# The front of a hybrid attention block as one program: banks emptied and keys normalised by VectorE, units in a new order

## The chip, the cores and the metric

One Trainium2 chip, eight cores, no exchange between them. Core 2r+e works on the 128 tokens of tile r and on half e of the output columns. Each core computes the keys and values of all 512 tokens for itself. The metric is the device time of the slowest core in microseconds (us); lower is better. Engines: TensorE (PE; PEld is its weight load), VectorE (DVE), ScalarE (ACT), GpSimd (POOL) and SyncE (SP), which issues nearly all DMAs.

## What is computed

```python
mod = silu(c) @ w_ada + b_ada
shift1, scale1, gate1, shift2, scale2, gate2 = split(mod, 6)
h = rms_norm(x, norm1_g) * (1 + scale1) + shift1
proj = h @ w_in                         # queries, keys, values, forget, gates
fq, fk, nq, k_slc, k_win = rms_norm(head by head)      # and rope for the last three
o_fox = forgetting attention(fq, fk, fv, log_sigmoid(fz))
o_nsa = compressed + selected + window attention(nq, ...)
x = x + gate1 * (concat(o_fox, o_nsa) @ w_out)
h = rms_norm(x, norm2_g) * (1 + scale2) + shift2
x = x + gate2 * (square(relu(h @ w_up)) @ w_down)
```

All is float32, x is 512 x 2048 and w_ada 2048 x 12288. What the change touches is the first three lines and the norms of the fourth, called "the front" here.

## The kernel before

**Pieces and units.** All weights come as pieces of 128x1024 float32 (512 KB), in one fixed order, `STREAM`, made by `weight_stream()`. A piece of kind "w" is one unit of work for TensorE: ScalarE makes a rounded copy (`split_hi`, L316), VectorE the rest (`split_lo`, L322), and each product is three matmuls (high by high, high by low, low by high; L407 to L409). A piece of kind "ada" is a part of w_ada: VectorE multiplies it by one column of silu(c) and adds it to an accumulator (`accumulate`, L338), and after 16 pieces, a section, TensorE sums over the partitions (`section_sums`, L395). The front has 89 units and 160 ada pieces; of the units, 56 are wide (seven blocks of eight units, 24 matmuls each, for all 512 tokens), one holds the forget and gate columns (48 matmuls) and 32 are narrow (four blocks of queries, 6 matmuls each, own tokens alone).

**Buffers.** SP loads pieces in the order of the stream, each as soon as the last user of its slot is done (`ring()`, `load_pieces`, L303). There are four slots (w_raw) and for the first 98 pieces a fifth (start_slot). Split weights have four buffers (`HL`): unit n+4 can be split once unit n is used. ScalarE and VectorE run three units ahead of TensorE (`AHEAD`), each in its written order.

**The order of the units.** The rows of h need the modulation, four column groups after four sections. So two units of each block come first (`EARLY`), their sums are kept in SBUF by ScalarE (`keep`, L557), and the other six follow, block by block: forget keys (blocks 0 and 1), their values (2, 3), selected and window keys and values (4, 5), the compressed blocks' input (6), then four query blocks (7 to 10). The ada pieces left are spread evenly up to the last four wide units.

**At the end of a block.** ScalarE copies the four banks to SBUF (`evacuate`, L756) once it has split the unit three ahead; GpSimd adds the early sum (`add`, L891); ScalarE squares, VectorE reduces by head (L817), ScalarE takes the root, VectorE the inverse, and GpSimd multiplies (L898, L927, L933). TensorE begins the next block when its banks are free. The low part of h for all groups but the first is also GpSimd's work (L515).

**Two programs.** Loading, norm and the first 20 units are one program (`phase_start`), the rest of the front another (`phase_project`); attention, output projection and MLP follow, untouched but for a count of sections.

## Time and profile before

| | |
|---|---|
| device time, three runs | median 1031.95 us (1031.67 to 1034.34) |
| profiled execution, span of the slowest core (core 5) | 1036.0 us |
| spans of the eight cores | 1019.0 to 1036.0 us |
| mean granted TensorE clock of core 5 | 0.929 |
| busy on core 5: PE, DVE, ACT, POOL | 87%, 74%, 51%, 23% |
| DMA, mean over the span | 272.99 MB, 263 GB/s |

The profile shows one execution. "Busy" is the share of the span in which an engine executes; the clock column is the share of full speed that TensorE was granted; the DMA share is the mean busy share of 16 DMA engines. All rows below are of core 5. The front ends, and attention begins, at 541.7 us of its span.

### The profile page before, as it was taken

To read this page: it belongs to the slowest core of one execution; us is meant where nothing else is said; L and a number is where in the kernel's file an instruction comes from. 1 tells how busy PE (TensorE), PEld (TensorE's weight loads), DVE (VectorE), ACT (ScalarE), POOL (GpSimd) and SP (SyncE) were. 2 spreads that over 40 slices of the span, in tenths; PEclk is the share of its full clock that TensorE was granted. 3 is DMA by queue.
4 is the path that set the end of the run, shared out by engine and by line. 5 is a ranking of instruction groups with operands and counts; after the bars stand their busy time and mean duration, and the time that the engine had idled before them with its cause. 6 is when DMAs were issued, how large, how long until landed. Compare 5 with 4: busy or idle time off the path is not lost. (4 is left out here: it accounts for less than half of the span.)

```text
span 1036.0 us, 11229 instructions; the slowest of 8 cores (1019.0 to 1036.0 us)
## 1 busy us (share of the span) xinstructions
PE 902.7 (87%) x4096; PEld 724.8 (70%) x4096; DVE 771.2 (74%) x768; ACT 531.6 (51%) x686; POOL 235.8 (23%) x145
## 2 busy tenths in 40 slices
PE   1788788999989998799878767889799999999997
PEld 1767576788778887687556555667678888877665
DVE  1677777788877766734778967668789999988776
ACT  4322553232332212225655465677678888877664
POOL 0000231222332203243218904632111111110000
PEclk9979899978787898999899999999999999999999
DMA  8979999987799998845883547579789999999995
GB/s 270 286 224 310 277 313 301 268 252 223 224 266 271 281 278 256 263 135 165 265 264 115 180 146 223 202 216 332 267 284 332 325 340 322 337 325 332 334 330 207
DMA packets 75175, 272.99 MB, mean 263 GB/s; under 512 B 8390, under 2 KB 9033, under 8 KB 74608
## 3 DMA queue, kind: packets, MB, share of 16 engines
q1 hardware_dynamic: 75024, 272.15, 83.3%
q8 instruction: 33, 0.54, 0.2%
q14 instruction: 22, 0.18, 0.1%
q0 software_dynamic: 96, 0.12, 0.0%
HBM read 271.59 MB, written 0.52 MB: 263 GB/s over the span
## 5 line engine op out<-in xcount | busy, mean ns | idle before, releaser
L316 ACT ACTIVATE w_hi<-w_raw 128x1024 fp32r<-128x1024 f32 x154 | 161.8, 1058 | 292.9 <-DMA w_raw<-in_weights 245.6
L322 DVE TENSOR_TENSOR w_lo<-w_raw,w_hi 128x1024 fp32r<-128x1024 f32 x154 | 207.5, 1361 | 107.7 <-ACT w_hi L316 106.7
L322 DVE TENSOR_TENSOR w_lo<-keys_values,w_hi 128x1024 fp32r<-128x1024 f32 x170 | 212.3, 1274 | 36.1 <-ACT w_hi L316 33.3
L338 DVE SCALAR_TENSOR_TENSOR ada_acc<-w_raw,c_col,ada_acc 128x1024 f32<-128x1024 f32 x137 | 192.9, 1408 | 37.2 <-DMA w_raw<-in_ada 29.6
L407 PE MATMUL product_bank<-w_hi,act_hi 128*128 128x512 f32 x448 | 192.8, 430 | 30.3 <-ACT keys_values L557 13.8
L316 ACT ACTIVATE w_hi<-keys_values 128x1024 fp32r<-128x1024 f32 x170 | 179.3, 1060 | 53.5 <-DMA keys_values<-in_weights 28.0
L408 PE MATMUL product_bank<-w_lo,act_hi 128*128 128x512 f32 x448 | 189.3, 423 | 0.0
L409 PE MATMUL product_bank<-w_hi,act_lo 128*128 128x512 f32 x448 | 188.8, 421 | 0.0
L407 PE MATMUL product_bank<-w_hi,o_hi 128*128 128x512 f32 x320 | 129.2, 404 | 7.8 <-DVE w_lo L322 2.7
L407 PEld LDWEIGHTS product_bank<-w_hi,act_hi 128*128 128x128 f32 x448 | 93.8, 209 | 57.4 <-DVE w_lo L322 19.4
L409 PE MATMUL product_bank<-w_hi,o_lo 128*128 128x512 f32 x320 | 125.0, 390 | 0.0
L408 PE MATMUL product_bank<-w_lo,o_hi 128*128 128x512 f32 x320 | 124.6, 390 | 0.0
L409 PEld LDWEIGHTS product_bank<-w_hi,act_lo 128*128 128x128 f32 x448 | 93.6, 209 | 20.6
L408 PEld LDWEIGHTS product_bank<-w_lo,act_hi 128*128 128x128 f32 x448 | 93.9, 210 | 18.9
L891 POOL TENSOR_TENSOR keys_values<-keys_values 128x512 f32<-128x512 f32 (+1 forms) x36 | 51.8, 1468 | 149.0 <-ACT keys_values L756 149.0
L407 PEld LDWEIGHTS product_bank<-w_hi,o_hi 128*128 128x128 f32 x320 | 60.1, 188 | 24.8 <-DVE w_lo L322 7.9
L409 PEld LDWEIGHTS product_bank<-w_hi,o_lo 128*128 128x128 f32 x320 | 60.1, 188 | 12.9
L408 PEld LDWEIGHTS product_bank<-w_lo,o_hi 128*128 128x128 f32 x320 | 60.2, 188 | 12.8 <-issue 1.2
L1793 POOL TENSOR_TENSOR relu<-relu 128x512 f32<-128x512 f32 x16 | 27.5, 1716 | 176.4 <-ACT relu L1737 176.4
L407 PE MATMUL product_bank<-w_hi,u_hi 128*128 128x512 f32 x128 | 53.5, 418 | 4.2 <-DVE w_lo L322 3.6
L408 PE MATMUL product_bank<-w_lo,u_hi 128*128 128x512 f32 x128 | 50.2, 392 | 0.0
L409 PE MATMUL product_bank<-w_hi,u_lo 128*128 128x512 f32 x128 | 50.1, 392 | 0.0
(240 smaller groups left out, 1162.1 us busy)
## 6 DMA issues: line engine op xcount, KB each, us to landing
keys_values<-in_weights SPq DMA_DIRECT2D x170, 512.0 KB, 15.7
w_raw<-in_weights SPq DMA_DIRECT2D x154, 512.0 KB, 6.0
w_raw<-in_ada SPq DMA_DIRECT2D x149, 512.0 KB, 6.2
start_slot<-in_ada SPq DMA_DIRECT2D x14, 512.0 KB, 6.8
keys_values<-in_ada SPq DMA_DIRECT2D x13, 512.0 KB, 6.8
keys_values<-in_x SPq DMA_DIRECT2D x4, 1024.0 KB, 12.2
start_slot<-in_weights SPq DMA_DIRECT2D x5, 512.0 KB, 6.8
tabs<-in_tabs SPq DMA_DIRECT2D x1, 640.0 KB, 5.7
```

The source lines that it names most:

```text
L316: nc.scalar.activation(s.w_hi[:, n % HL], s.slots[SLOT[i]], ACT.Copy).then_inc(s.w_hi_ready, 1)
L322: nc.vector.tensor_tensor(s.w_lo[:, n % HL], s.slots[SLOT[i]], s.w_hi[:, n % HL].bitcast(F32), ALU.subtract).then_inc(s.w_lo_ready, 1)
L338: nc.vector.scalar_tensor_tensor(out=s.acc[:, j % 2], in0=s.slots[SLOT[i]], scalar=c, in1=s.acc[:, j % 2], op0=ALU.mult, op1=ALU.add).then ...
L407: nc.tensor.matmul(out, a_hi, b_hi, start=start, stop=False)
L408: nc.tensor.matmul(out, a_hi, b_lo, start=False, stop=False)
L409: return nc.tensor.matmul(out, a_lo, b_hi, start=False, stop=stop)
L891: op = nc.gpsimd.tensor_tensor(kst[:, m, :] if b < 2 else early, kst[:, m, c], early, ALU.add)
L1793: nc.gpsimd.tensor_tensor(v, v, v, ALU.mult).then_inc(sq_done, 1)
```

## The change

1. `phase_start` and `phase_project` become `phase_front`, one program with one order per engine.
2. The first section of the modulation (16 pieces) is laid out as two halves of eight pieces, each for two column groups of h instead of four; VectorE works on each such piece in two instructions of 512 columns. Unit 0 needs the first half alone. Eight more slots (`ACT_SLOTS`, in the space of h that is written later) take pieces 6 to 13, so that 13 pieces are issued before any is used.
3. `EARLY` becomes 2, 2, 2, 4, 4, 4, 4: 22 early units instead of 14. The blocks end in a new order (`FINISHED`): two of the query blocks, 16 narrow units, stand behind block 2.
4. The ada pieces are spread over wide units alone, and up to two units before the end of the last wide block. The fifth slot is kept for 105 pieces instead of 98.
5. VectorE adds a bank and its early sum in one instruction from PSUM (L849 of the new kernel) in place of ScalarE's copy and GpSimd's add; it normalises keys and queries (L866, L872, L875) and makes the low part of h (L840), all GpSimd's before. ScalarE squares 128 columns at a time and sums in the same instruction, so VectorE's reduction is gone.
6. x is transposed column group by column group through three banks, in between the first sections and unit 0.

```diff
-EARLY = 2
-SECOND = EARLY * B_Q
-UNIT_Z = SECOND + 8 - EARLY
...
+EARLY = (2, 2, 2, 4, 4, 4, 4)
+FQ_FIRST = B_Q + 2
+FINISHED = ((0, 1, 2, FQ_FIRST, FQ_FIRST + 1, 3, 4, 5, 6, B_Q, B_Q + 1))
...
+def unit_order():
+
+    out = [(b, u) for b in range(B_Q) for u in range(EARLY[b])]
+    for b in FINISHED:
+        out += [(b, u) for u in units_of(b)] + ([Z] if b == 0 else [])
+    return out
+
...
-    paced = range(AHEAD, SECOND + 2 * (ADA1 - 2))
-    ada1 = [("ada", a) for a in range(PER, PER * ADA1)]
-    for i, n in enumerate(paced):
-        out += ada1[i * len(ada1) // len(paced):(i + 1) * len(ada1) // len(paced)] + [("w", n)]
...
+    out = [("ada", a) for a in range(8)] + [("w", 0)] + [("ada", a) for a in range(8, PER)] + [("w", 1), ("w", 2)]
+    first = UNIT[3, 0] + 2
+    second, third = range(PER, 2 * PER), range(2 * PER, PER * ADA1)
+    for i, n in enumerate(range(3, first)):
+        out += [("ada", second[x]) for x in range(i * PER // (first - 3), (i + 1) * PER // (first - 3))] + [("w", n)]
+    for i, n in enumerate(range(first, SECOND)):
+        lo, hi = i * len(third) // (SECOND - first), (i + 1) * len(third) // (SECOND - first)
+        out += [("ada", third[x]) for x in range(lo, hi)] + [("w", n)]
     left = [("ada", a) for a in range(PER * ADA1, POOL_FIRST)]
...
-    first, last = paced[-1] + 1, unit_in(B_Q, 0)
...
+    wide = [n for n in range(SECOND, UNIT[B_Q, 0] - 2) if n == UNIT_Z or ORDER[n][0] < B_Q]
     given = 0
-    for n in range(first, UNIT_END):
+    for n in range(SECOND, UNIT_END):
+        if n in wide:
+            due = len(left) * (wide.index(n) + 1) // len(wide)
+            out += left[given:due]
+            given = due
...
+ACT_SLOTS = range(START_SLOT + 1, START_SLOT + 9)
+START_END = PLACE["w", UNIT_Z - 2] + 1
...
+        if i < R + 1 + len(ACT_SLOTS):
+            active = (*active, *ACT_SLOTS)
...
+    if q < HALF_SECTIONS:
+        for kk in range(2):
+            c = s.c_col[:, 3, 2 * (a % 8) + kk:2 * (a % 8) + kk + 1]
+            piece, acc = s.slots[SLOT[i]][:, kk * 512:(kk + 1) * 512], s.acc[:, q % 2, kk * 512:(kk + 1) * 512]
+            if a % 8 == 0:
+                op = nc.vector.tensor_scalar(acc, piece, c, None, ALU.mult)
+            else:
+                op = nc.vector.scalar_tensor_tensor(out=acc, in0=piece, scalar=c, in1=acc, op0=ALU.mult, op1=ALU.add)
...
+def await_start(pe, s, b, u, m):
+
+    if b >= B_Q:
+        pe.wait_ge(*{B_Q: (s.bank_free[0], B_Q), B_Q + 1: (s.bank_free[1], B_Q), FQ_FIRST: (s.gates_ready, 1),
+                     FQ_FIRST + 1: (s.bank_free[3], B_FV + 1)}[b])
+    elif u == 0:
+        if b:
+            pe.wait_ge(s.bank_kept[m], b)
+    elif b == 0:
+        pe.wait_ge(s.bank_kept[m], B_Q)
+    else:
+        pe.wait_ge(s.bank_free[m], b)
+        if b == B_FV + 1 and m == 3:
+            pe.wait_ge(s.q_copied, 2)
+
...
+            def squares(b, first, last):
+                i0 = SQUARES_BEFORE[b]
+                for i in range(first, last):
+                    if b >= B_Q:
+                        act.wait_ge(s.q_copied, (FQ_FIRST, FQ_FIRST + 1, B_Q, B_Q + 1).index(b) + 1)
+                    else:
+                        act.wait_ge(s.bank_free[i // 4 if b < 2 else i // 2], b + 1)
+                    if i0 + i >= 8:
+                        act.wait_ge(squared, i0 + i - 7)
+                    nc.scalar.activation(sq[:, (i0 + i) % 8, :], norm_source(b, i), ACT.Square,
+                                         accum_out=st[:, NORM[b][0], 0, i:i + 1]).then_inc(squared, 1)
...
+            turn_x(0)
+            turn_x(1)
+            pe.wait_ge(ones_set, 1)
+            section_sums(nc, pe, s, 0)
+            turn_x(2)
+            project_unit(nc, pe, s, 0, 0)
+            turn_x(3)
+            pe.wait_ge(x_turned_read, 4 * TM - 1)
+            keep_warm(nc, s, s.mb[1], 12)
+            section_sums(nc, pe, s, 1)
+            keep_warm(nc, s, s.mb[1], 6)
...
+            def first_keys(q):
+
+                dve.wait_ge(mod_ready, q + 1)
+                dve.wait_ge(x_turned_read, 4)
+                for k in (2 * q, 2 * q + 1):
+                    nc.vector.tensor_scalar(xT[0][:, k, :], xT[0][:, k, :], s.mod[:, 0, k:k + 1], s.mod[:, 1, k:k + 1],
+                                            ALU.mult, ALU.add).then_inc(mod_first, 1)
+                low_of(2 * q, 2 * q + 2)
+
+            def low_of(first, last):
...
+            def evacuate(b, m):
+
+                if b == 1 and m == 0:
+                    dve.wait_ge(turned, 4)
+                await_bank(dve, s, b, 7, m)
+                for c, kept in result_of(s, b, m):
+                    op = nc.vector.tensor_tensor(kst[:, m, :] if b < 2 else kept, s.gb[m][:, c], kept, ALU.add)
+                op.then_inc(s.bank_free[m], 1)
...
+            def normalise(b, first, last):
+
+                if b < 2:
+                    for m in range(first // 4, last // 4):
+                        v = kst[:, m, :].rearrange("p (h d) -> p h d", h=4)
+                        nc.vector.tensor_tensor(v, v, st[:, NORM[b][0], 3, 4 * m:4 * m + 4].unsqueeze(2).broadcast_to([P, 4, HD]),
+                                                ALU.mult).then_inc(normed, 1)
+                    return
+                for i in range(first, last):
+                    v, r = norm_source(b, i), st[:, NORM[b][0], 3, i:i + 1]
+                    if b >= FQ_FIRST:
+                        nc.vector.tensor_scalar(v, v, r, None, ALU.mult).then_inc(normed, 1)
+                    else:
+                        row = {B_SLC: 1, B_WIN: 2}.get(b, 0)
+                        nc.vector.scalar_tensor_tensor(out=v, in0=v, scalar=r, in1=s.gain_bc[:, row, :], op0=ALU.mult,
+                                                       op1=ALU.mult).then_inc(normed, 1)
...
+            vector_stream(nc, dve, s, 4, behind(0))
+            modulation(0)
+            first_keys(0)
+            vector_stream(nc, dve, s, behind(0), PLACE["ada", PER - 1] + 1)
+            modulation(1)
...
+                closing = b if n >= SECOND and u == 7 and b < B_Q else None
+                for i in range(first, last):
+                    vector_stream(nc, dve, s, i, i + 1)
+                    if i == first:
+                        past = ended(n, 1) if n > SECOND else None
...
+                        past = ended(n, 4) if n > SECOND else None
+                        if past in NORM:
+                            inverse(past)
+                            normalise(past, 0, NORM[past][1] if past >= B_Q else NORM[past][1] // 2)
+                        past = ended(n, 5) if n > SECOND else None
+                        if past in NORM and past < B_Q:
+                            normalise(past, NORM[past][1] // 2, NORM[past][1])
+                    if closing is not None and i - first < 3:
+                        evacuate(closing, i - first)
+                if closing is not None:
+                    for m in range(min(last - first, 3), 3):
+                        evacuate(closing, m)
...
-            def add(b):
-
-                for m in range(4):
-                    pool.wait_ge(s.bank_free[m], b + 1)
-                    for c, early in result_of(s, b, m):
-                        op = nc.gpsimd.tensor_tensor(kst[:, m, :] if b < 2 else early, kst[:, m, c], early, ALU.add)
-                    op.then_inc(added, 1)
-
-            def normalise(b):
-                pool.wait_ge(rstd, NORM[b][0] + 1)
-                for m in range(TM):
-                    v = kst[:, m, :].rearrange("p (h d) -> p h d", h=4)
-                    nc.gpsimd.tensor_tensor(v, v, st[:, NORM[b][0], 3, 4 * m:4 * m + 4].unsqueeze(2).broadcast_to([P, 4, HD]),
-                                            ALU.mult).then_inc(normed, 1)
-
```

**The order on VectorE, at the first units.** L335 and L338 of the old kernel are the ada pieces and L322 the low part of a unit; in the new one they are L354, L356, L361, L363 and L335. L638 to L655 (new L819 to L840) are the modulation and the first columns of h. Before:

```order
L638 TENSOR_TENSOR mod<-misc_bank,cols 128x4
L639 TENSOR_TENSOR mod<-misc_bank,cols 128x4
L643 SCALAR_TENSOR_TENSOR mod<-mod,cols 128x4
L651 TENSOR_SCALAR keys_values<-keys_values,mod 128x512 x4
L655 TENSOR_TENSOR act_lo<-keys_values,act_hi 128x512 x4
L322 TENSOR_TENSOR w_lo<-w_raw,w_hi 128x1024 x2
L335 TENSOR_SCALAR ada_acc<-start_slot,c_col 128x1024
L338 SCALAR_TENSOR_TENSOR ada_acc<-w_raw,c_col,ada_acc 128x1024 x2
L322 TENSOR_TENSOR w_lo<-w_raw,w_hi 128x1024
L338 SCALAR_TENSOR_TENSOR ada_acc<-w_raw,c_col,ada_acc 128x1024
```

Now, from the low part of unit 0 on:

```order
L335 TENSOR_TENSOR w_lo<-act_slots_49,w_hi 128x1024
L819 TENSOR_TENSOR mod<-misc_bank,cols 128x2
L820 TENSOR_TENSOR mod<-misc_bank,cols 128x2
L824 SCALAR_TENSOR_TENSOR mod<-mod,cols 128x2
L833 TENSOR_SCALAR keys_values<-keys_values,mod 128x512 x2
L840 TENSOR_TENSOR act_lo<-keys_values,act_hi 128x512 x2
L354 TENSOR_SCALAR ada_acc<-act_slots_50,c_col 128x512 x2
L356 SCALAR_TENSOR_TENSOR ada_acc<-act_slots_50,c_col,ada_acc 128x512 x6
L356 SCALAR_TENSOR_TENSOR ada_acc<-w_raw,c_col,ada_acc 128x512 x8
L819 TENSOR_TENSOR mod<-misc_bank,cols 128x2
L820 TENSOR_TENSOR mod<-misc_bank,cols 128x2
L824 SCALAR_TENSOR_TENSOR mod<-mod,cols 128x2
```

The work on the first columns of h stands twice, for two columns each, and eight ada pieces (16 instructions) have moved behind its first half.

**The order on VectorE, where block 3 closes** (forget values; the unit three ahead is split meanwhile). L368 (new L393) reads a late section. Before:

```order
L322 TENSOR_TENSOR w_lo<-w_raw,w_hi 128x1024
L338 SCALAR_TENSOR_TENSOR ada_acc<-w_raw,c_col,ada_acc 128x1024 x3
L322 TENSOR_TENSOR w_lo<-w_raw,w_hi 128x1024
L335 TENSOR_SCALAR ada_acc<-w_raw,c_col 128x1024
L338 SCALAR_TENSOR_TENSOR ada_acc<-w_raw,c_col,ada_acc 128x1024
L322 TENSOR_TENSOR w_lo<-w_raw,w_hi 128x1024
L338 SCALAR_TENSOR_TENSOR ada_acc<-w_raw,c_col,ada_acc 128x1024 x3
L322 TENSOR_TENSOR w_lo<-w_raw,w_hi 128x1024
```

Now; L858 and L872 normalise a query block, L849 empties a bank:

```order
L858 RECIPROCAL front_work<-front_work 128x4
L872 TENSOR_SCALAR keys_values<-keys_values,front_work 128x128 x4
L849 TENSOR_TENSOR keys_values<-product_bank,keys_values 128x512
L363 SCALAR_TENSOR_TENSOR ada_acc<-w_raw,c_col,ada_acc 128x1024
L849 TENSOR_TENSOR keys_values<-product_bank,keys_values 128x512
L363 SCALAR_TENSOR_TENSOR ada_acc<-w_raw,c_col,ada_acc 128x1024
L849 TENSOR_TENSOR keys_values<-product_bank,keys_values 128x512
L335 TENSOR_TENSOR w_lo<-w_raw,w_hi 128x1024
L363 SCALAR_TENSOR_TENSOR ada_acc<-w_raw,c_col,ada_acc 128x1024
L849 TENSOR_TENSOR keys_values<-product_bank,keys_values 128x512
L363 SCALAR_TENSOR_TENSOR ada_acc<-w_raw,c_col,ada_acc 128x1024 x2
```

Four adds from PSUM stand between pieces now, the last behind the low part of the unit three ahead. Before, ScalarE's four copies stood behind its split of that unit.

**The order on VectorE, at the last wide units** (the end of block 6). L817, L821 and L825 (new L854, L858) are statistics of a norm. Before:

```order
L322 TENSOR_TENSOR w_lo<-w_raw,w_hi 128x1024
L338 SCALAR_TENSOR_TENSOR ada_acc<-w_raw,c_col,ada_acc 128x1024 x2
L322 TENSOR_TENSOR w_lo<-w_raw,w_hi 128x1024 x3
L817 TENSOR_REDUCE proj_stats<-proj_sq 128x4 x2
L821 TENSOR_SCALAR proj_stats<-proj_stats 128x8
L322 TENSOR_TENSOR w_lo<-w_raw,w_hi 128x1024
L825 RECIPROCAL proj_stats<-proj_stats 128x8
L322 TENSOR_TENSOR w_lo<-w_raw,w_hi 128x1024 x13
```

Now:

```order
L363 SCALAR_TENSOR_TENSOR ada_acc<-w_raw,c_col,ada_acc 128x1024 x3
L335 TENSOR_TENSOR w_lo<-w_raw,w_hi 128x1024
L363 SCALAR_TENSOR_TENSOR ada_acc<-w_raw,c_col,ada_acc 128x1024
L854 TENSOR_SCALAR front_work<-front_work 128x8
L363 SCALAR_TENSOR_TENSOR ada_acc<-w_raw,c_col,ada_acc 128x1024 x2
L335 TENSOR_TENSOR w_lo<-w_raw,w_hi 128x1024 x2
L858 RECIPROCAL front_work<-front_work 128x8
L875 SCALAR_TENSOR_TENSOR keys_values<-keys_values,front_work,gain_bc 128x128 x4
L849 TENSOR_TENSOR keys_values<-product_bank,keys_values 128x256 x6
L335 TENSOR_TENSOR w_lo<-w_raw,w_hi 128x1024
L849 TENSOR_TENSOR keys_values<-product_bank,keys_values 128x256 x2
```

Before, the ada pieces end here five units (w_lo) ahead of the first query unit; now they go on until two units before it.

## Rows read from the trace of the kernel before

**Rows 1.** Windows: us; busy PE, PEld, DVE, ACT, POOL; clock; DMA share; GB/s.

```profile
53.00:75.00 22.00, 19.99 (x76) 16.73 (x76) 15.68 (x22) 5.15 (x7) 0.00 (x0) 0.71 0.66 207
75.00:200.00 125.00, 107.40 (x468) 87.43 (x469) 93.21 (x79) 49.59 (x78) 22.88 (x12) 0.95 0.95 297
200.00:300.00 100.00, 96.58 (x384) 79.94 (x383) 81.17 (x76) 31.11 (x42) 32.84 (x19) 0.80 0.81 237
300.00:438.00 138.00, 125.52 (x513) 104.13 (x511) 97.75 (x80) 29.54 (x38) 28.60 (x18) 0.85 0.92 271
438.00:476.00 38.00, 36.00 (x150) 29.61 (x151) 11.40 (x12) 13.24 (x19) 15.71 (x14) 0.91 0.43 136
476.00:542.00 66.00, 52.45 (x216) 39.33 (x215) 46.39 (x47) 38.33 (x45) 16.12 (x13) 0.93 0.81 249
700.00:1036.00 336.00, 317.59 (x1393) 250.09 (x1391) 285.32 (x257) 246.92 (x268) 36.27 (x19) 0.99 0.95 313
```

**Rows 2.** DMA issues of SP from 75 to 200 us: count, size, median us to landing.

```profile
w_raw<-in_ada SPq DMA_DIRECT2D x43, 512.0 KB, 6.5
w_raw<-in_weights SPq DMA_DIRECT2D x14, 512.0 KB, 6.7
start_slot<-in_ada SPq DMA_DIRECT2D x9, 512.0 KB, 6.2
start_slot<-in_weights SPq DMA_DIRECT2D x4, 512.0 KB, 6.6
```

**Rows 3.** DMA issues of SP from 300 to 438 us.

```profile
w_raw<-in_ada SPq DMA_DIRECT2D x50, 512.0 KB, 5.9
w_raw<-in_weights SPq DMA_DIRECT2D x21, 512.0 KB, 5.4
```

**Rows 4.** DMA issues of SP from 476 to 537 us.

```profile
w_raw<-in_weights SPq DMA_DIRECT2D x31, 512.0 KB, 5.4
```

**Rows 5.** Timeline of ScalarE: start, duration, operation, idle before; units 4, 24, 53, 91.

```profile
75.16 1.06 ACT L316 ACTIVATE w_hi<-w_raw 128x1024 fp32r<-128x1024 f32 x1 [7.82 <-DMA w_raw<-in_weights]
...
217.47 1.06 ACT L316 ACTIVATE w_hi<-w_raw 128x1024 fp32r<-128x1024 f32 x1 [7.25 <-DMA w_raw<-in_weights]
...
438.31 1.06 ACT L316 ACTIVATE w_hi<-w_raw 128x1024 fp32r<-128x1024 f32 x1 [3.10 <-DMA w_raw<-in_weights]
439.28 2.04 ACT L756 ACTIVATE keys_values<-product_bank 128x512 f32<-128x512 f32 x4
...
536.21 1.06 ACT L316 ACTIVATE w_hi<-w_raw 128x1024 fp32r<-128x1024 f32 x1 [0.68 <-DMA w_raw<-in_weights]
```

**Rows 6.** Timeline of TensorE: block 6 begins, attention begins.

```profile
440.00 0.76 PE L407 MATMUL product_bank<-act_hi,w_hi 128*128 128x512 f32 x1 [6.42 <-ACT keys_values L756]
...
541.71 0.66 PE L1165 MATMUL misc_bank<-base_consts,keys_values 128*128 128x128 f32 x2 [4.04 <-PEq L669]
```

**Rows 7.** Timeline of ScalarE in block 6: two units in a row.

```profile
458.78 1.06 ACT L316 ACTIVATE w_hi<-w_raw 128x1024 fp32r<-128x1024 f32 x1 [4.28 <-PE product_bank L409]
464.22 1.06 ACT L316 ACTIVATE w_hi<-w_raw 128x1024 fp32r<-128x1024 f32 x1 [4.38 <-PE product_bank L409]
```

**Rows 8.** Timeline at 60 us: unit 0 begins, units 1 and 2, the next issue.

```profile
60.29 0.80 PE L407 MATMUL product_bank<-w_hi,act_hi 128*128 128x512 f32 x1 [0.98 <-DVE act_lo L655]
61.35 2.35 DVE L322 TENSOR_TENSOR w_lo<-w_raw,w_hi 128x1024 fp32r<-128x1024 f32 x2
62.60 0.33 SPq L303 DMA_DIRECT2D w_raw<-in_weights  x1
```

**Rows 9.** Line L338 on VectorE from 200 to 438 us: min/median/max ns.

```profile
L338 DVE SCALAR_TENSOR_TENSOR ada_acc<-w_raw,c_col,ada_acc x81: 1175/1285/3255, 200.4 to 437.8; 128x1024 f32<-128x1024 f32 x81
```

**Rows 10.** VectorE instruction that reads a product bank, whole span.

```profile
L1607 DVE TENSOR_TENSOR out_gated<-product_bank,gate_bc x4: 684/684/684, 703.4 to 734.5; 128x512 f32<-128x512 f32 x4
```

**Rows 11.** Timeline near 420 us: GpSimd and VectorE.

```profile
419.19 2.90 POOL L927 TENSOR_TENSOR keys_values<-keys_values,proj_stats 128x1024 f32<-128x1024 f32 x1 [14.37 <-DVE proj_stats L825]
420.48 6.05 DVE L338 SCALAR_TENSOR_TENSOR ada_acc<-w_raw,c_col,ada_acc 128x1024 f32<-128x1024 f32 x2
```

727 lines of the change are left out of this document (342 added, 385 removed).

## The prediction

> **What bounds the kernel now.** I read the windows of the slowest core first, then SP's issues, then the timelines at the places where a stage turns.
>
> The windows [rows 1] show three kinds of stretch. From 700 us the DMA share is 0.95 at 313 GB/s: there the bytes set the time. In the front they nearly do so from 75 to 200 us (0.95, 297 GB/s) and from 300 to 438 us (0.92, 271 GB/s). But from 200 to 300 us the share is 0.81 (237 GB/s), from 438 to 476 us 0.43 (136 GB/s), and from 476 to 542 us 0.81. TensorE is busy for 36.0 of 38 us in the second of these: block 6 has no ada pieces left in its last units, so SP has almost nothing to load, and then come 32 narrow units in which a piece feeds only 6 matmuls. TensorE and the DMA take turns being the bound. Over the front (to 541.7 us) the two fill each other's time badly.
>
> The pace of a piece follows from SP's issues. With five slots it is 70 pieces in 125 us, 1.786 us each [rows 2]; with four slots and mixed pieces 71 in 138 us, 1.944 us [rows 3]; with four slots and narrow units 31 in 61 us, 1.97 us [rows 4]. A wide unit takes TensorE 5.44 us, start to start [rows 7]. A wide unit with three ada pieces is four pieces, 7.8 us by the DMA: while the pieces are mixed, the DMA is the longer one, even if TensorE takes 5.44/0.80 = 6.8 us at the mean clock of 0.80 (1 is its level of 2.4 GHz) that was granted from 200 to 300 us [rows 1].
>
> The front's landmarks [rows 5, 6]: unit 4 (the 27th piece) is split at 75.2 us, unit 24 (the 106th) at 217.5, unit 53 at 438.3, the last one that the front splits, unit 91 (the 252nd), at 536.2, and attention begins at 541.7. From unit 24 on that is 2.18 us for each piece, though no kind of piece needs more than 1.97.
>
> **The change part by part.** The sum is made for core 5 with its span of 1036.0 us. The median of the runs is 1031.95, so 4.05 is taken off at the end.
>
> *Up to unit 4: nothing (75.2).* Thirteen pieces in advance and half sections bring unit 0 forward, but the next stall stays. Before, TensorE begins unit 0 at 60.3 us, and SP issues unit 3 at 62.6, when VectorE has made the low part of unit 1 at 61.35 [rows 8]. Now VectorE works on ada pieces 8 to 15 only behind the first half's columns of h, and the low part of unit 1 stands behind the second half's. By my estimate the first half ends near 44 us (before, all of it ended at 60.3, and eight of 16 pieces at some 1.8 us each land later than what it needs now), eight pieces at 1.285 [rows 9] end near 55, and the sum, the modulation and two columns near 62. So the slot for unit 3 comes free within a microsecond or two of where it did, and the DMA share of 0.66 from 53 to 75 us [rows 1] is not mended. Bounds: 7 us better (the lost third of 22 us given back whole), 3 us worse. TensorE is one unit ahead, which hides it from keep and bank waits but moves no transfer.
>
> *Five slots up to the 105th piece.* 78 pieces at 1.786 are 139.3 us: 214.5. The pace is taken over because the mix of this stretch is 3.5 pieces for a unit, 6.3 us against TensorE's 5.44.
>
> *The other 146 pieces.* 111 belong to wide units and the forget unit, at 1.944: 215.8. 35 are narrow or behind the end of the wide ones, at 1.97: 69.0. Sum 284.8, so 499.3.
>
> *The last two wide units* have no ada pieces. TensorE needs 2 x 5.44, the DMA 2 x 1.97, and the split of a unit waits for the unit four before it: 6.9 us in which the slots are full. This is what is left of the 38 us stretch at 136 GB/s.
>
> *Banks emptied by VectorE.* It reads a product bank in 0.684 us [rows 10]. Seven blocks close, with four adds each. Three stand between pieces, where a piece waits for the DMA anyway; one is counted at each: 7 x 0.684 = 4.8. In return TensorE waits less at a block's begin. Before, block 6 waited 6.42 us for ScalarE [rows 6], which copied at 439.28 only once unit 53, three ahead, had landed and was split at 438.31 [rows 5]; now the first add stands one piece behind the low part of the unit two ahead. It comes some three pieces earlier, about 5.8 us a block. I give nothing for it: where the DMA is the bound, TensorE has this time to spare (7.8 against 5.44). It is cover, and if it were gone, the six later boundaries would cost up to 5.8 each.
>
> *Norms by VectorE, squares by ScalarE.* Behind the last unit a copy, squares, a root, an inverse and a product stand in one row, 5.5 us before (536.2 to 541.7). GpSimd's product becomes four short ones, the square four short ones: 5.5 again, within 1 us.
>
> *GpSimd falls silent.* Line L338 takes 1.285 us in the median and up to 3.255 [rows 9]. Near 420 us GpSimd begins a long product at 419.19, and the two ada pieces that VectorE begins at 420.48 take 6.05 us instead of 2.57 [rows 11]. This goes. I count nothing, as the pace of [rows 3] is that of the DMA, but it is what pays for VectorE's new work. The Trainium skill says it as a rule (SBUF — State Buffer, section on SBUF's two separate sides): VectorE with two SBUF inputs and GpSimd take a shared port pair in turn, as an exclusive lock, and the loser fully blocks. The trace agrees. Against the change speaks another line of the Trainium skill (Advanced Engine Details and Errata, The Read-Write Bubble): ScalarE is closer to PSUM, VectorE to SBUF. By it, emptying banks on VectorE is the wrong way round; the rows give 0.684 us against ScalarE's 0.51 (four copies in 2.04), 28 x 0.17 = 4.8 us in all and off the path, so the sum would hardly differ by the one or the other.
>
> Sum: 75.2 + 139.3 + 284.8 + 6.9 + 4.8 + 5.5 = 516.5 us for the begin of attention, against 541.7: 25.2 us earlier. What follows is untouched, and its long part moves at the pace of its bytes from whenever it begins. 1031.95 - 25.2 = 1007.
>
> **The rivals.**
>
> *A. VectorE is the bound in the middle (1022).* From the 106th piece to the end of block 2 stand 55 pieces: 41 ada at 1.285, 14 units at about 1.2 [rows 8], 12 adds, 8 products and 4 low parts at 0.684, 86 us of 106.9, 80%, and the forget chain is not in it. VectorE never had a larger share in the front than 0.81, in the window from 200 to 300 us, and there the DMA moved 237 GB/s. If its short waits for ScalarE and TensorE make that the limit, a piece takes 1.944 x 271/237 = 2.22 us: 55 x 0.28 = 15 us lost. For: the share. Against: GpSimd was busy there for 33 us and slowed it.
>
> *B. The slower side (1038).* The adds wait in VectorE's order for TensorE's last unit of a block, and behind them stand the pieces whose slots SP needs. If TensorE lags by more than three units at each closing, in both stretches of wide units (55 and 57 pieces), the pace of 2.22 us holds for 112 pieces: 31 us, 1007 + 31 = 1038. It decides from 25.2/112 = 0.22 us a piece, or 3.6 us at each of seven closings. For: the clock was 0.80 for 100 us, and TensorE lags there. Against: even at 0.80 a unit is 6.8 us against 7.8.
>
> *C. The full pace (977).* If the four slots were slow because VectorE released them late (GpSimd's lock, 2.18 us on the whole), the mixed pieces may take 1.786 as with five: 111 x 0.158 = 17.5, and neither the 6.9 nor the 4.8 shows: 29 us more. Against: the narrow units, with no ada pieces at all, took 1.97.
>
> *D. Nothing arrives (1032).* The gain is made and lost again behind the front. Little speaks for it: nothing there waits for a fixed time.
>
> **How the numbers follow.** Forecast 0.50, A 0.18, C 0.14, B 0.12, D 0.06. Faster by over 0.3% (3 us, about what a measurement tells from no change): 0.50 + 0.18 + 0.14 = 0.82; within it 0.06; slower 0.12. The forecast's own range is 995 to 1016 (7 better or 3 worse at the start, 6 us either way for the pace). The range goes from 982, which leaves out most of C, to 1035, which leaves out B: 8 in 10 are in it.
>
> **What would show it.** Unit 4 split near 75 us; the 105th piece near 214; the DMA share at 0.9 or more in every window from 75 to about 440 us, with no stretch under 200 GB/s but a short one at the last wide units; the two query blocks in the middle at 1.97 us a piece; VectorE's line for ada pieces at 1.285 with no long ones; TensorE's waits at a block's begin under 6 us; attention near 516. I would be wrong if VectorE's adds wait for TensorE by more than 3.6 us a closing, if SP's pace in the middle is 2.2 us a piece, or if the start stalls longer than before.

## The result, and the profile after

The changed kernel took 1054.98 us in the median (1050.99 to 1057.57, four runs) against 1031.81 (1021.74 to 1034.34): 1.0237 times the time before, interval 1.0155 to 1.0319. In a second comparison it took 1043.29, 1.0113 (1.0013 to 1.0213). It is slower both times, where 1007 was forecast with a range up to 1035. Both comparisons are outside the range. Medians and ranges of times in this document are of all executions, while the ratios and their intervals leave out those in a slower state, in which the cores of one die show a lower granted clock and the time is some per cent longer.

All rows of after in this section are of core 1, its slowest (span 1049.2 us). Its landmarks against those that the prediction set:

| | predicted | measured | longer by |
|---|---|---|---|
| unit 4 is split | 75.2 | 77.3 | +2.1 |
| to unit 26 (five slots end, 105 pieces) | 139.3 | 154.2 | +14.9 |
| to unit 40 (55 mixed pieces) | 106.9 | 109.1 | +2.2 |
| to unit 56 (16 pieces of the middle query blocks) | 31.5 | 48.5 | +17.0 |
| to unit 72 (57 mixed pieces) | 110.8 | 107.7 | -3.1 |
| to unit 76 (end of the wide units) | 14.8 | 26.9 | +12.1 |
| to unit 91 | 29.6 | 29.0 | -0.6 |
| attention begins | 516.5 | 557.8 | +41.3 |

The predicted stretches are pieces times pace, the one to unit 76 with the 6.9 us for the full slots; the tail and the adds, 10.3 predicted, took 5.1. The rows add up to the last line within 2 us, which is the one piece that the cut into stretches counts twice. Three rows carry all of it. Behind the front nothing was lost on this core: from the begin of attention to the end of the span 491.4 us here, 494.3 before (1036.0 less the 541.7 of [rows 6]). Cores 4 and 5, which end almost as late (1048.6 and 1049.1), need 503.1 and 500.5 there, 11 and 6 us more than in the kernel before: their granted clock is 0.81 from 800 to 900 us, where it is 1.00 on core 1 here and on the same two cores before.

The timeline of ScalarE in after, with the splits that mark these stretches (start, duration, operation, idle before it and what ended it), answers to [rows 5]:

```profile
77.33 1.06 ACT L329 ACTIVATE w_hi<-w_raw 128x1024 fp32r<-128x1024 f32 x1 [6.33 <-DMA w_raw<-in_weights]
...
231.50 1.06 ACT L329 ACTIVATE w_hi<-w_raw 128x1024 fp32r<-128x1024 f32 x1 [6.93 <-DMA w_raw<-in_weights]
...
340.62 1.06 ACT L329 ACTIVATE w_hi<-w_raw 128x1024 fp32r<-128x1024 f32 x1 [3.92 <-DMA w_raw<-in_weights]
...
344.19 1.06 ACT L329 ACTIVATE w_hi<-w_raw 128x1024 fp32r<-128x1024 f32 x1 [0.98 <-PE product_bank L441]
350.49 1.06 ACT L329 ACTIVATE w_hi<-w_raw 128x1024 fp32r<-128x1024 f32 x1 [5.24 <-PE product_bank L441]
356.80 1.06 ACT L329 ACTIVATE w_hi<-w_raw 128x1024 fp32r<-128x1024 f32 x1 [5.24 <-PE product_bank L441]
...
364.72 1.06 ACT L329 ACTIVATE w_hi<-w_raw 128x1024 fp32r<-128x1024 f32 x1
...
389.16 1.06 ACT L329 ACTIVATE w_hi<-w_raw 128x1024 fp32r<-128x1024 f32 x1 [1.16 <-DMA w_raw<-in_weights]
...
496.86 1.06 ACT L329 ACTIVATE w_hi<-w_raw 128x1024 fp32r<-128x1024 f32 x1 [0.19 <-DMA w_raw<-in_weights]
...
507.44 1.06 ACT L329 ACTIVATE w_hi<-w_raw 128x1024 fp32r<-128x1024 f32 x1 [6.17 <-PE product_bank L441]
...
512.88 1.06 ACT L329 ACTIVATE w_hi<-w_raw 128x1024 fp32r<-128x1024 f32 x1 [3.21 <-PE product_bank L441]
...
518.32 1.06 ACT L329 ACTIVATE w_hi<-w_raw 128x1024 fp32r<-128x1024 f32 x1 [2.80 <-PE product_bank L441]
...
523.76 1.06 ACT L329 ACTIVATE w_hi<-w_raw 128x1024 fp32r<-128x1024 f32 x1 [4.38 <-PE product_bank L441]
...
552.73 1.06 ACT L329 ACTIVATE w_hi<-w_raw 128x1024 fp32r<-128x1024 f32 x1 [1.91 <-DMA w_raw<-in_weights]
```

Look at 344, 350 and 357 us. These are the narrow units 41 to 43 (unit 44 is the one at 364.72), yet their splits come 6.3 us apart, and what ends each wait is TensorE and no longer the DMA. From 507 to 524 us the same is seen at units 73 to 76. A split of unit n needs the buffer of unit n-4, and that is still a wide one. In between stands no ada piece, so SP has nothing to load. The windows of after (columns as in [rows 1]) show what the DMA does meanwhile:

```profile
53.00:75.00 22.00, 19.15 (x122) 16.98 (x120) 15.45 (x23) 7.95 (x12) 0.00 (x0) 0.96 0.69 205
75.00:200.00 125.00, 117.58 (x446) 98.06 (x446) 82.95 (x78) 41.79 (x63) 0.00 (x0) 0.76 0.85 266
...
200.00:300.00 100.00, 96.68 (x394) 80.22 (x393) 73.94 (x76) 31.81 (x65) 0.00 (x0) 0.87 0.90 269
300.00:345.00 45.00, 40.05 (x153) 32.44 (x152) 32.00 (x37) 14.59 (x44) 1.72 (x3) 0.74 0.85 255
345.00:365.00 20.00, 20.00 (x82) 16.77 (x81) 8.32 (x11) 3.81 (x6) 0.00 (x0) 0.81 0.32 111
365.00:385.00 20.00, 18.91 (x77) 15.47 (x75) 12.62 (x11) 13.80 (x22) 0.00 (x0) 0.81 0.69 198
385.00:405.00 20.00, 7.37 (x26) 4.97 (x24) 13.77 (x18) 4.26 (x5) 0.00 (x0) 0.70 0.93 279
...
500.00:510.00 10.00, 9.98 (x37) 8.09 (x38) 5.27 (x12) 3.50 (x17) 0.00 (x0) 0.83 0.33 117
510.00:520.00 10.00, 10.00 (x46) 8.29 (x45) 1.89 (x3) 2.33 (x3) 0.00 (x0) 1.00 0.30 105
520.00:558.00 38.00, 30.23 (x141) 23.40 (x140) 27.24 (x44) 20.27 (x37) 1.07 (x6) 1.00 0.71 227
```

The one stretch of before at 136 GB/s [rows 1] has become two: 345 to 365 us at 111 GB/s, and 500 to 520 at 117 and 105. In both TensorE is busy throughout. From 385 to 405 us it is the other way round: the DMA moves 279 GB/s and TensorE works 7.37 us of 20, because the narrow units are used up and it stands ahead of a section sum whose ada pieces are only now coming. And the first long stretch, 75 to 200 us, moved 266 GB/s where before it was 297: TensorE is busy 117.58 of 125 us there at a clock of 0.76, against 107.40 at 0.95.

The waits of TensorE from 60 to 560 us (total, times, longest), and two of the prediction's suspects, VectorE's line of adds (duration min/median/max in ns, then what it waited for) and its line of ada pieces:

```profile
PE misc_bank L427 <- DVE ada_acc L363: 24.7, 4, 17.1
PE product_bank L439 <- DVE keys_values L849: 12.4, 5, 5.0
...
L849 DVE TENSOR_TENSOR keys_values<-product_bank,keys_values x36: 408/678/692, 256.8 to 526.0; 128x512 f32<-128x512 f32 x20, 128x256 f32<-128x256 f32 x16
...
  PE misc_bank L765: 4.0, 1
  PE product_bank L441: 1.1, 2
...
L363 DVE SCALAR_TENSOR_TENSOR ada_acc<-w_raw,c_col,ada_acc x123: 1178/1283/1289, 67.1 to 493.1; 128x1024 f32<-128x1024 f32 x123
```

L427 is the section sum; the wait of 17.1 us is the one behind the middle query blocks. VectorE's adds waited for TensorE's products 1.1 us in all, and once 4.0 us for its transposes of keys (L765): 5.1 us, where rival B needed 3.6 us at each of seven closings. Its mechanism is there, at a fifth of the size. An ada piece takes 1.283 us and never more than 1.289, where before there were some of 3.255 [rows 9].

### The profile page after: what moved, and what is told of

Its sections match the earlier page's. It is cut to its first block and busy times, and to the rows that moved or that the text cites. A ratio compares the mean times of both kernels' runs of the same rounds, so it can differ in the third digit from the quotient of the medians.

```text
span 1049.2 us, 11307 instructions; the slowest of 8 cores (1025.9 to 1049.2 us)
## 1 busy us (share of the span) xinstructions
PE 919.4 (88%) x4084; PEld 740.0 (71%) x4084; DVE 767.9 (73%) x859; ACT 526.7 (50%) x769; POOL 122.5 (12%) x79
## 5 line engine op out<-in xcount | busy, mean ns | idle before, releaser
L329 ACT ACTIVATE w_hi<-w_raw 128x1024 fp32r<-128x1024 f32 x152 | 159.4, 1058 | 283.8 <-DMA w_raw<-in_weights 245.8
L335 DVE TENSOR_TENSOR w_lo<-w_raw,w_hi 128x1024 fp32r<-128x1024 f32 x152 | 196.1, 1304 | 116.2 <-ACT w_hi L329 115.2
L335 DVE TENSOR_TENSOR w_lo<-keys_values,w_hi 128x1024 fp32r<-128x1024 f32 x170 | 212.5, 1275 | 35.3 <-ACT w_hi L329 32.6
L439 PE MATMUL product_bank<-w_hi,act_hi 128*128 128x512 f32 x432 | 190.5, 441 | 24.3 <-DVE w_lo L335 10.5
L440 PE MATMUL product_bank<-w_lo,act_hi 128*128 128x512 f32 x432 | 186.9, 433 | 0.0
L441 PE MATMUL product_bank<-w_hi,act_lo 128*128 128x512 f32 x432 | 186.7, 432 | 0.0
L363 DVE SCALAR_TENSOR_TENSOR ada_acc<-w_raw,c_col,ada_acc 128x1024 f32<-128x1024 f32 x123 | 157.5, 1281 | 27.9 <-DMA w_raw<-in_ada 23.6
L427 PE MATMUL misc_bank<-ones,ada_acc 128*128 128x1 f32 x144 | 24.1, 297 | 24.7 <-DVE ada_acc L363 24.7
```

The lines of the kernel that those rows point to most:

```text
L329: nc.scalar.activation(s.w_hi[:, n % HL], s.slots[SLOT[i]], ACT.Copy).then_inc(s.w_hi_ready, 1)
L335: nc.vector.tensor_tensor(s.w_lo[:, n % HL], s.slots[SLOT[i]], s.w_hi[:, n % HL].bitcast(F32), ALU.subtract).then_inc(s.w_lo_ready, 1)
L363: nc.vector.scalar_tensor_tensor(out=s.acc[:, q % 2], in0=s.slots[SLOT[i]], scalar=c, in1=s.acc[:, q % 2], op0=ALU.mult, op1=ALU.add).then ...
L427: mm = nc.tensor.matmul(s.mb[2][:, 8 * j + t:8 * j + t + 1], acc[:, t * P:(t + 1) * P], s.ones[:, 0:1], start=True, stop=True)
L439: nc.tensor.matmul(out, a_hi, b_hi, start=start, stop=False)
L440: nc.tensor.matmul(out, a_hi, b_lo, start=False, stop=False)
```

## Experiments

Twelve kernels ran in three sets, each set with the kernel before beside it on one chip. Two theories were set against each other at first, and two came with the second set:

- **Theory 1, the keeps.** ScalarE keeps an early sum (L643) ahead of a split and waits for TensorE there: 27.8 us, 16 times, from 75 to 235 us. This holds up the splits in the five-slot stage.
- **Theory 2, the places of the ada pieces.** A change from wide to narrow units stops the stream, because the pieces stand with the wrong units; it holds at both such places, and in the kernel before at its one.
- **Theory 3, the early units.** Four early units of each later block are too dense for TensorE in the five-slot stage.
- **Theory 4, the sums.** TensorE waits ahead of a section sum for VectorE's last ada piece; one unit later it would not.

**The changed kernel again (after_again).**

> The changed kernel once more, as the measure for the others beside it. Expected: 1.5% to 3% above the kernel before, the front's end (attention begins) some 15 us later than before on the slowest core, unit 26 split near 231 us, 49 us for the 16 query pieces in the middle (units 41 to 56), 27 us from unit 72 to unit 76.

Measured 1043.29 us, 1.0113 (1.0013 to 1.0213), less than the 1.5% that were expected at least: on its slowest core, core 2, attention begins at 547.9 us, 6 us behind before and not 15. The stretch at the middle query blocks took 43.3 us there instead of 49, and from unit 72 to unit 76 it took 27.0. This is what the versions of the changed kernel below are held against.

**The keeps one unit later (keep_late).**

```diff
-                early = n < SECOND and u == EARLY[b] - 1
-                if early:
-                    for m in range(3):
-                        keep(b, m)
+                before = ORDER[n - 1] if 1 <= n <= SECOND else None
+                if before is not None and before[1] == EARLY[before[0]] - 1:
+                    for m in range(4):
+                        keep(before[0], m)
...
-                if early:
-                    keep(b, 3)
```

> One edit to the changed kernel: ScalarE keeps a block's early sum one unit later, as before the change, behind the split of the unit three ahead instead of ahead of it. Theory 1 (ScalarE waits for TensorE ahead of that split, so slots fill and the DMA stops at the ends of the early blocks): unit 26 is split at 216 to 221 us instead of 231, no 10 us stretch between 80 and 230 us under 200 GB/s, the whole 9 to 14 us faster than the changed kernel. Rival (TensorE, at a clock near 0.81 from 110 us on and with 22 early units, is the bound there): unit 26 stays at 229 to 233 us and the time the same within 3 us.

Measured 1040.55, 1.0074 (1.0028 to 1.0121). That is 0.4% under after_again, inside both intervals. The waits of ScalarE on core 5, the slowest, from 75 to 235 us:

```profile
ACT w_hi L329 <- PE product_bank L441: 49.6, 11, 6.2
...
ACT keys_values L643 <- PE product_bank L441: 13.9, 17, 1.0
```

The wait of the keeps is half of that on core 1 of after, and the next splits now wait 49.6 us for the same TensorE. Unit 26 is split at 231.7 us, no earlier than before the edit. The cores at the higher clock gained a little: 142 to 146 us from unit 4 to unit 26, against 144 to 149 in after_again. Theory 1, which wanted 9 to 14 us, falls: the keep was in the main only the first instruction to show that TensorE was behind.

**The pieces placed by the unit four before (ada_shift).** A wide unit's buffer is what the split four units later waits for, so that is where ada pieces are wanted:

```diff
-    wide = [n for n in range(SECOND, UNIT[B_Q, 0] - 2) if n == UNIT_Z or ORDER[n][0] < B_Q]
+    wide = [n for n in range(SECOND, UNIT[B_Q, 0] + 4) if n - 4 == UNIT_Z or ORDER[n - 4][0] < B_Q]
```

> One edit to the changed kernel: an ada piece stands before unit n where unit n-4 is wide (the one whose use frees the split buffer), not where unit n itself is wide. Theory 2 (at each change from wide to narrow units the next four splits each wait for a wide unit of 5.4 to 6.3 us, and with no ada pieces left in the stream there the DMA stands still, 17 and 12 us beyond forecast): both stretches under 200 GB/s (345 to 375 and 500 to 525 us) go, attention begins 20 to 29 us earlier than in the changed kernel, which puts it 5 to 15 us under the kernel before. Rival (TensorE's work is the bound and those stretches only show it catching up): time the same within 4 us.

Measured 1025.19, 0.9913 (0.9870 to 0.9956): 2.0% under after_again, 18 us. One line turns the loss into a gain. The windows of its core 0, the slowest:

```profile
345.00:375.00 30.00, 25.29 (x111) 19.93 (x110) 20.73 (x19) 16.36 (x25) 0.00 (x0) 0.94 0.82 276
...
500.00:525.00 25.00, 20.20 (x95) 15.24 (x94) 16.78 (x19) 16.31 (x29) 0.00 (x0) 1.00 0.82 270
```

Both stretches under 200 GB/s are gone, and attention begins at 527.9 us.

**No middle query blocks (no_middle).** All four query blocks stand at the end again, so one of the two changes from wide to narrow is gone (the norms and waits that go with the blocks follow):

```diff
-FINISHED = ((0, 1, 2, FQ_FIRST, FQ_FIRST + 1, 3, 4, 5, 6, B_Q, B_Q + 1))
+FINISHED = ((0, 1, 2, 3, 4, 5, 6, FQ_FIRST, FQ_FIRST + 1, B_Q, B_Q + 1))
...
-    wide = [n for n in range(SECOND, UNIT[B_Q, 0] - 2) if n == UNIT_Z or ORDER[n][0] < B_Q]
+    wide = [n for n in range(SECOND, UNIT[FQ_FIRST, 0] - 2) if n == UNIT_Z or ORDER[n][0] < B_Q]
```

> One edit to the changed kernel: the two query blocks in the middle go to the end, ahead of the other two, with ada pieces in the wide units alone as before. Theory 2 (each change from wide to narrow units costs): one of two such places goes, 12 to 17 us faster than the changed kernel, and the last one costs as before. Rival (a change in the middle is repaid later, as TensorE is behind anyway): the same within 4 us. Second rival (the narrow units in the middle let the DMA catch up): slower by up to 8 us.

Measured 1033.94, 1.0027 (0.9984 to 1.0069), 0.9% under after_again and less than the 12 to 17 us that theory 2 expected. The two intervals overlap, but nine of the ten executions lie between 1030.1 and 1036.3 us and all four of after_again between 1041.9 and 1044.4. The windows of its core 0:

```profile
345.00:365.00 20.00, 16.28 (x83) 13.77 (x82) 17.36 (x19) 4.33 (x5) 0.00 (x0) 0.98 0.92 281
...
460.00:480.00 20.00, 20.00 (x90) 16.57 (x89) 9.40 (x18) 7.65 (x15) 0.84 (x4) 1.00 0.25 82
```

The hole at 345 us is gone (281 GB/s), the one at the end stays (82 GB/s). If the 9 us are taken for the place in the middle, the other 9 of ada_shift's 18 are left for the one at the end. nomid_shift, below, is 1.3% under no_middle and bears this out.

**The same in the kernel before (before_shift).**

```diff
-        due = min(len(left), -(-len(left) * (n + 1 - first) // (last - 4 - first)))
+        due = min(len(left), -(-len(left) * (n + 1 - first) // (last + 3 - first)))
```

> The kernel before with one edit: its left ada pieces are spread up to two units behind the last wide one (to the piece before unit 60) instead of up to unit 53. It has one change from wide to narrow units, with a stretch at 136 GB/s for 38 us. Theory 2 (ada pieces must stand in the stream where the split of a unit waits for a wide one): the stretch goes, attention begins 12 to 20 us earlier, the whole 1.2% to 2% faster than the kernel before. Rival (the DMA's pace in the front sets the end and TensorE only waits elsewhere): the same within 0.4%.

Measured 1013.42, 0.9827 (0.9785 to 0.9869). The windows of its core 1:

```profile
405.00:443.00 38.00, 36.30 (x160) 29.93 (x160) 29.85 (x26) 10.10 (x14) 14.66 (x10) 0.96 0.86 265
438.00:476.00 38.00, 29.49 (x113) 21.34 (x113) 27.63 (x23) 20.14 (x23) 14.23 (x10) 0.96 0.87 281
```

Here unit 53 is split at 405 us, so the first window is the stage that [rows 1] has from 438 to 476 us: 265 GB/s instead of 136. The second is that window's own time, at 281. Theory 2 holds in a kernel that has nothing else of the change, and this edit of one number is faster than both kernels.

**Both together, and fewer early units (nomid_shift, shift_early2).** nomid_shift is no_middle with the pieces placed by the unit four before; shift_early2 is ada_shift with `EARLY` all 2 and the old even spread of the first ada pieces, which leaves the fifth slot to 23 pieces fewer.

> The changed kernel with all narrow units at the end and the ada pieces placed by the unit four before. Beside the kernel before with the same placement it tells what the rest of the change (VectorE's emptying and norms, 22 early units, half sections) is worth. Theory 2: 0.4% to 1% faster than the changed kernel with the shift alone has no reason in it, so 0.987 to 0.995 of the kernel before. Rest of the change worth nothing: the same as the kernel before with shifted pieces, within 0.4%. Rest of the change costs (22 early units against TensorE's clock): 0.5% to 1.5% slower than that one.

> The changed kernel with shifted ada pieces and two early units in every block (14 instead of 22), the first 64 ada pieces spread as before the change; the fifth slot serves 82 pieces instead of 105, which by the paces measured before is worth 3.6 us. Theory 3 (four early units of the later blocks make TensorE the bound from 80 to 230 us, 1.97 us a piece instead of 1.79): the 79 pieces behind unit 4 take 139 to 145 us instead of 148 to 154, the whole 4 to 10 us faster than with shifted pieces alone. Rival (the number of early units does not matter, TensorE's clock does): the same within 4 us, or slower by the 3.6.

Measured 1023.93 (0.9895, 0.9844 to 0.9945) and 1021.98 (0.9900, 0.9869 to 0.9932), the same as ada_shift. So once the pieces stand right, the middle query blocks neither gain nor cost, and 22 early units are no better and no worse than 14: shift_early2 misses the 4 to 10 us of theory 3. All three lie 0.7 to 0.9% above before_shift, though the interval of nomid_shift overlaps with its: something else in the changed kernel seems still to cost that.

**The section sums one unit later (shift_sums, sums_only, before_shift_sums).** The edit, on ada_shift, on the changed kernel, and (with j for q) on before_shift:

```diff
-        out.setdefault(next(x for kind, x in STREAM[i:] if kind == "w") - AHEAD + 1, []).append(q)
+        out.setdefault(next(x for kind, x in STREAM[i:] if kind == "w") - AHEAD + 2, []).append(q)
```

> The changed kernel with shifted ada pieces, and TensorE's sum of each section one unit later in its order. TensorE stood idle for 25 to 30 us in all ahead of those sums for VectorE's last piece of the section, 17 us of it once behind the narrow units. Theory 4 (these waits put TensorE behind and so hold the splits): 5 to 15 us faster than with shifted pieces alone, and its clock higher. Rival (TensorE has that time to spare, the DMA sets the pace there): the same within 3 us.

> The changed kernel with the section sums one unit later and nothing else. Theory: the waits ahead of the sums make the five-slot stage 15 us too long (they stop TensorE, and the clock is at 0.81 after them); then unit 26 is split near 219 us instead of 229 to 232, the waits ahead of the sums are under 3 us, and the time is about 1043.3 - 9 = 1034, 1.002 of before. The two stretches without ada pieces stay (28 pieces at the middle query blocks, DMA under 200 GB/s). Rival: the stage's length is set by TensorE's 22 units alone, and what is won there is lost in the stretches that follow: 1041 to 1045, 1.009 to 1.013.

> The kernel before with both edits: ada pieces go on to the last wide unit's successor by three, and TensorE's section sums stand one unit later. Theory: the wait ahead of a sum (13.1 us in four groups in the kernel before, longest 7.1) is a cost by itself, whatever kernel it stands in; then it is 0.3 to 0.9% under the kernel before with the first edit alone (1013.4 us): 1004 to 1010 us, 0.973 to 0.980 of before. Rival: the sums mattered only because the changed kernel has its early units closer together and lags there; then nothing more than 1013 us, 0.981 to 0.984.

Measured: shift_sums 1015.63 (0.9830, 0.9775 to 0.9886), 0.8% under ada_shift; sums_only 1035.63 (1.0027, 0.9997 to 1.0058), 0.9% under after_again, again with overlapping intervals, but with nine of twelve executions from 1028.6 to 1037.5 us; before_shift_sums 1012.18 (0.9830, 0.9781 to 0.9879), the same as before_shift. The waits of TensorE on core 1 from 60 to 560 us, in ada_shift:

```profile
PE misc_bank L427 <- DVE ada_acc L363: 7.5, 3, 4.7
```

In shift_sums no such wait is left on any core, and in sums_only none over 2.4 us. Unit 26 is split at 213 to 221 us on the eight cores of sums_only, against 219 to 232 in after_again. So theory 4 holds for the changed kernel, and its rival for the kernel before, where TensorE waited ahead of the sums too (6.0 us, three times, on core 5). The expectation for before_shift_sums had the theory at 1004 to 1010; that was wrong. Why the same wait costs in the one kernel and not in the other is not shown. The rival names the denser early units, but shift_early2, which has 14 of them as the kernel before and the sums where they were, did not come down to before_shift; its shorter use of the fifth slot, 3.6 us by its expectation, covers only half of the distance.

**The adds one unit later (shift_evac_late).** On ada_shift, VectorE's four adds of a block move behind the split of one more unit (the main lines of the edit):

```diff
-                closing = b if n >= SECOND and u == 7 and b < B_Q else None
+                closing = ended(n, 1) if n > SECOND else None
+                closing = closing if closing is not None and closing < B_Q else None
...
-                        if past is not None and past < B_Q:
-                            evacuate(past, 3)
...
-                    for m in range(min(last - first, 3), 3):
+                    for m in range(min(last - first, 3), 4):
```

> The changed kernel with the ada pieces placed by the unit four before, and VectorE's four adds from PSUM one unit later, so that they never wait for TensorE's last unit of the block. Theory that VectorE's order couples SP to TensorE: faster than with the shift alone (1025.2 and 1022.0 in two forms) by 3 to 8 us, 1014 to 1022. Rival: the adds did not hold VectorE, but TensorE's next block now waits for its banks by one unit of VectorE's work longer: the same or up to 6 us slower, 1024 to 1031.

Measured 1016.89, 0.9874 (0.9828 to 0.9919), which is in the range of the theory (1014 to 1022) and not in that of the rival (1024 to 1031). What VectorE's adds waited for on core 1 of ada_shift (total, times, longest):

```profile
DVE keys_values L849 <- PE misc_bank L765: 7.0, 1, 7.0
DVE keys_values L849 <- PE product_bank L441: 3.7, 1, 3.7
```

All eight cores of ada_shift have such waits, 3.1 to 9.1 us for the transposes, and no core of shift_evac_late has one. So the coupling that rival B described was there, and the edit took it away. What it costs is not settled: the ratio is 0.4% under that of ada_shift, the intervals overlap by half, and anything from nothing to 10 us fits them.

**Keeps and sums later (shift_keep_sums).** keep_late's edit on shift_sums.

> The changed kernel with the shift, the later sums and ScalarE's keeping of early sums one unit later. Theory: with the sums' waits gone, ScalarE's wait for TensorE ahead of the keeps is what still ties the splits to TensorE in the first 22 units: unit 26 at 214 to 217 us and 1010 to 1013, 0.4% under the version without it (1015.6). Rival: with the sums out of the way nothing waits there, and the later keep only delays TensorE at seven block begins: 1015 to 1019.

Measured 1025.87 in the median of seven executions from 1013.54 to 1059.98, 0.9849 (0.9794 to 0.9904), and unit 26 at 216 to 219 us. It is not told apart from shift_sums, and the theory (unit 26 at 214 to 217) not from its rival.

## Why the prediction was wrong

**The step that failed first: "the last two wide units", 6.9 us.** The mechanism was named right (the split of a unit waits for the unit four before it, the slots are full) and counted wrong. I counted two units without ada pieces. But behind them come four narrow ones whose splits wait for the last four wide ones, and they were counted at 1.97. In the timeline above units 71 and 72, the last wide ones, are split 1.3 us apart; unit 73 follows 10.6 us later and units 74 to 76 at TensorE's 5.44 us each. Together that is 26.9 us for four pieces where 14.8 stood: 12.1 more.

**The same term was missing in the middle.** In the prediction the two query blocks behind block 2 ran "at 1.97 us a piece". There the ada pieces go on up to the last wide unit, so four splits wait: from unit 40 to unit 44 it took 24.1 us (340.62 to 364.72), two of the four steps 6.3 us each, where 4 x 1.97 = 7.9 stood. That is 16.2 of the 17.0. The 6.3 belong to the clock of 0.81; cores 2 to 7 of the same execution needed 40.6 to 43.6 us from unit 40 to unit 56, 9 to 12 more than the 31.5. ada_shift takes both places away and no_middle one of them. Their times price each at some 9 us of the whole, less than the stretches on core 1 are longer.

**The second failed step: five slots, 139.3 us.** The argument was that 3.5 pieces for a unit take 6.3 us and TensorE 5.44, so TensorE has time to spare. The 6.8 us that a unit takes by the same text at a clock of 0.80 were held only against the 7.8 us of the four-piece mix; against 6.3 there was nothing to spare. In fact TensorE on core 1 was busy all the time from 110 to 220 us and set the pace. The timeline of TensorE in after, around one of its waits (idle in brackets):

```profile
94.58 0.43 PE L440 MATMUL product_bank<-w_lo,act_hi 128*128 128x512 f32 x1
94.84 0.43 PE L441 MATMUL product_bank<-w_hi,act_lo 128*128 128x512 f32 x1
98.92 3.58 PE L427 MATMUL misc_bank<-ones,ada_acc 128*128 128x1 f32 x16 [3.65 <-DVE ada_acc L363]
...
107.20 0.63 PE L441 MATMUL product_bank<-w_hi,act_lo 128*128 128x512 f32 x1
107.62 0.48 PE L439 MATMUL product_bank<-w_hi,act_hi 128*128 128x512 f32 x1
...
108.72 0.43 PE L440 MATMUL product_bank<-w_lo,act_hi 128*128 128x512 f32 x1
108.98 0.43 PE L441 MATMUL product_bank<-w_hi,act_lo 128*128 128x512 f32 x1
```

It waits 3.65 us ahead of a section sum. Up to 107.6 us a matmul then starts every 0.43 us, with a granted clock of 0.50 from 98 to 107 us, its lower level of 1.2 GHz. After that one starts every 0.26 us, and it stays at 0.26 for over 100 us, where 0.227 is full speed (5.44 us for 24). The wait didn't bring the 0.26: the matmuls ahead of it, at 94.58 and 94.84 us, are already that far apart. Twenty-four matmuls at 0.263 are the 6.3 us of a unit, less than 5.44/0.80 = 6.8: the pace fell less than the granted clock. The 6.3 us are also those of 3.5 pieces: nothing is left for the sums and for catching up. Not every core is hit. The windows from 110 to 220 us, of cores 1 and 2 of after:

```profile
110.00:220.00 110.00, 110.00 (x426) 91.94 (x425) 75.76 (x77) 43.98 (x67) 0.00 (x0) 0.79 0.81 250
...
110.00:220.00 110.00, 105.48 (x465) 86.67 (x464) 80.22 (x80) 43.57 (x67) 0.00 (x0) 0.97 0.84 266
```

Cores 0, 1, 4 and 5 are at 0.79 or 0.80 and need 152 to 154 us from unit 4 to unit 26; cores 2, 3, 6 and 7 are at 0.94 to 0.98 and need 145 to 149. So of the 14.9 us about 7 are the clock and 8 are what all cores have. sums_only, almost without the waits and with no core at the low clock, needs 138 to 144, 141 in the mean: nearly the 139.3 of the prediction, so about 6 of the 8 are the waits ahead of the sums.

**What was right.** The start (+2.1 us). The mixed pieces at 1.944 us (+2.2 and -3.1): rival A, VectorE as the bound, would have lost 15 us from unit 26 to unit 40, and rival C, the full pace, would have won 55 x 0.158 = 8.7. GpSimd's blocking of VectorE went away; the Trainium skill's rule of the shared port pair (SBUF — State Buffer, SBUF: two separate sides) agrees, with 1.289 us as the longest ada piece now against 3.255. It paid for nothing that the time shows. The tail took 5.1 us. The adds, 4.8 in the sum, can't be seen.

**The rivals.** The time is on the side of B, by neither its place nor its price. B looked for the coupling where VectorE's adds wait for TensorE, 5.1 us in all on core 1; most of it sat where ScalarE's splits wait for TensorE. D, a gain lost behind the front, is refuted: no gain was there to lose, as attention begins at 557.8 us and not before 541.7.

**Where the expected gain went.** With the failed steps mended, shift_sums begins attention at 522.4 us on its slowest core and stands at 0.983. The kernel before with one edit, before_shift, begins it at 517.4 and stands at 0.983 too. Some 16 of the 25.2 us that I gave to the change were the hole of [rows 1] at 136 GB/s: the 38 pieces from unit 53 to unit 91, all of them weights, took 97.9 us before [rows 5], at 1.97 they take 74.9, and 6.9 of the difference were left standing. A new placement of the ada pieces closes it. The rest was mostly the pace of the mixed stretch: the 108 pieces from unit 24 to unit 53 took 220.8 us, at 1.944 they take 210.0. The other parts (half sections, more early units, banks emptied by VectorE, the middle blocks) together bring nothing that these runs can tell; they were not priced one by one, but for the middle blocks and the early units.

## What to carry to other kernels

When a stream of loads feeds buffers that another engine frees, filler pieces belong where the buffer that is waited for is slow to come free, as many units later as there are buffers, and not beside the slow unit itself. At each change from slow to fast units count one full depth of buffers at the slow pace, whatever stands at the fast one. And before a stretch is packed denser, compare the two engines' paces at the clock that the stretch may get, with the waits of both in it: slack of a few per cent is none.
